# Both key heads' value products in column halves of one bank, with three blocks of the second layer searched in its recurrent half and other job orders

### What does this kernel compute?

```python
sc = jnp.einsum('bthd,bsd->bths', qi, ki_all)
sc = jnp.einsum('bths,bth->bts', jax.nn.relu(sc), w)
sc = jnp.where(admissible[None], sc, -jnp.inf)
vals, idx = lax.top_k(sc, topk)
...
logits = jnp.einsum('bthgd,btshd->bthgs', qg, kg) * (HEAD_DIM ** -0.5)
p = jax.nn.softmax(logits, axis=-1)
o = jnp.einsum('bthgs,btshd->bthgd', p, vg)
...
out = x + jnp.einsum('btm,md->btd', y, w_out)
```

### Which lines change?

It does four things.

- In the attention half the steps go by pairs: both key heads for one block of 128 keys. The value product of head 0 writes partitions 0 to 63 of the bank and that of head 1 partitions 64 to 127, in halves of 256 columns, four matmuls in turn. The values lose their 65th column.
- The sums of the probabilities are formed apart: the exponentials of a block's first pair land in `psum`, those of later pairs are added to it, head 0's on VectorE and head 1's on GpSimd, and 8 matmuls by a column of constants (`sums`) end it. One `out_copy`, one `out_turn` and one `normalise` a block replace two each.
- In the second layer, blocks 2, 5 and 7 are scored, searched and masked in the recurrent half, in slots between its own work; the masks go to memory and are loaded in the attention half. The recurrent half of that layer is written out block by block instead of a loop.
- The order of blocks and the wished places and weights of `plan()` are given for each layer; some of its costs differ. `yt`, `xr` and `oT` have one buffer instead of two, `pt` has four instead of three.

```diff
+FINDS = ((), ((2, 3), (5, 7), (7, 12)))
+FIND_SLOTS = ("early", "turned", "turned", "parts", "gates", "gates", "square", "input", "input", "keys")
...
+URGE_0 = {"SP": 0, "PE": 0, "ACT": 99, "POOL": 0, "DVE": 34}
+URGE_1 = {"SP": 0, "PE": 17, "ACT": 11, "POOL": 9, "DVE": 61}
+ORDER_0 = [1, 0, 3, 8, 12, 13, 9, 7, 15, 10, 11, 14, 16, 4, 6, 5, 2]
+ORDER_1 = [2, 1, 5, 0, 6, 7, 10, 12, 16, 11, 15, 14, 13, 3, 9, 8, 4]
...
-    BLOCKS = [1, 2, 0, 4, 6, 7, 8, 10, 9, 12, 11, 14, 15, 13, NB, 3, 5]
-    FIRST_SEARCHED = [b for b in BLOCKS if (b == NB and PAST + TS > K_S) or (b < NB and (b + 1) * P > K_P)][:2]
+    BLOCKS = [[min(b, NB) for b in order] for order in (ORDER_0, ORDER_1)]
+    FOUND = [[s for s, _ in finds] for finds in FINDS]
...
+            FIND_BANKS = (TR[0], TR[1], OU, TR[0], TR[1], ATT, OU, TR[1])
...
+            scored_in, counted_in, masked_in, tiles_before = {}, {}, {}, [0]
+            for k, (found, first) in enumerate(finds):
+                for i in range(len(find_tiles(k))):
+                    scored_in[first + i] = (k, i)
+                tiles_before.append(tiles_before[-1] + len(find_tiles(k)))
+                b, at = first + len(find_tiles(k)) - 1, FIND_SLOTS.index("square")
+                for i in range(NIT):
+                    counted_in.setdefault((b, FIND_SLOTS[at]), []).append((k, i))
+                    b, at = (b, at + 1) if at + 1 < len(FIND_SLOTS) else (b + 1, 0)
+                masked_in[b + 1 if at else b] = k
...
+                def load_find(k):
+                    found = finds[k][0]
+                    sp.wait_ge(st_ki, 64 * (found + 1))
+                    sp.wait_ge(st_iq, 64 * (found + 1))
+                    sp.wait_ge(st_v, 32 * (found + 1))
+                    wait(sp, find_sem["stored"], 16 * k)
+                    if k == 0:
+                        sp.dma_start(find_pw, c_pow[:, :]).then_inc(find_sem["powers"], 16)
+                    load_find_keys(k, 0)
+                    sp.dma_start(find_q, iq16_d[found, :, :]).then_inc(find_sem["queries"], 16)
+                    sp.dma_start(find_w, iw_d[found, :, :]).then_inc(find_sem["queries"], 16)
...
+                def score(t, *hs):
+                    if scored(t) is None:
+                        return
+                    k, i = scored(t)
+                    wd = find_tiles(k)[i][1]
+                    for h in hs:
+                        bank = FIND_BANKS[h]
+                        if h == 0:
+                            pe.wait_ge(find_sem["keys"], 32 * (tiles_before[k] + i + 1))
+                            pe.wait_ge(find_sem["queries"], 32 * (k + 1))
+                        if h == 2:
+                            pe.wait_ge(sh_ok, 2 * t)
+                            pe.wait_ge(yb_ok, 2 * t)
+                        if h == 5:
+                            pe.wait_ge(ql_ok, t)
+                        if h in (3, 4, 6, 7):
+                            pe.wait_ge(find_sem["added"], tile_no(k, i, {3: 0, 4: 1, 6: 2, 7: 4}[h]))
+                        q = find_q[:, h * P:(h + 1) * P]
+                        mm(bank[:, 0:wd], q, find_keys[:, 0, 0:wd], start=True, stop=False)
+                        mm(bank[:, 0:wd], q, find_keys[:, 1, 0:wd], start=False, stop=True).then_inc(find_sem["scored"], 1)
...
                 def block_of(t, T, par):
                     pe.wait_ge(hTh_ok, t + 1)
                     project(t, T, par, "bqf")
+                    score(t, 1)
...
+                for t in range(1 if finds else NB - 1, NB):
+                    block_of(t, P, t % 2)
...
+                def cut(t, *hs):
+                    for h in hs if scored(t) is not None else ():
+                        k, i = scored(t)
+                        tile = FIND_BANKS[h][:, 0:find_tiles(k)[i][1]]
+                        act.wait_ge(find_sem["scored"], tile_no(k, i, h))
+                        A(tile, tile, ACT.Relu).then_inc(find_sem["cut"], 1)
+                def count(t, slot):
+                    for k, i in counts(t, slot):
+                        W = (finds[k][0] + 1) * P
+                        if i:
+                            act.wait_ge(find_sem["halved"], NIT * k + i)
+                        else:
+                            act.wait_ge(find_sem["bracketed"], k + 1)
+                        A(find_signs[:, 0:W], find_sc[:, 0:W], ACT.Sign, scale=-1.0, bias=find_value("mid"),
+                          accum_out=find_value("cnta")).then_inc(find_sem["counted"], 1)
...
+                    count(t, "early")
+                    cut(t, 0)
...
+                    cut(t, 1, 2, 3, 4)
+                    count(t, "turned")
...
+                def halve(todo):
+                    for k, i in todo:
+                        W, n = (finds[k][0] + 1) * P, NIT * k + i + 1
+                        pool.wait_ge(find_sem["counted"], n)
+                        nc.gpsimd.tensor_scalar(find_value("dlt"), find_value("cnta"), float(W - 2 * K_P), find_stp[:, i:i + 1],
+                                                ALU.is_le, ALU.mult).then_inc(find_sem["stepped"], 1)
+                        pool.wait_ge(find_sem["stepped"], n)
+                        nc.gpsimd.tensor_scalar(find_value("mid"), find_value("mid"), find_value("dlt"), find_stp[:, i + 1:i + 2],
+                                                ALU.add, ALU.subtract).then_inc(find_sem["halved"], 1)
...
+                        dve.wait_ge(find_sem["cut"], n)
+                        if h == 0:
+                            dve.wait_ge(find_sem["queries"], 32 * (k + 1))
+                            V.tensor_scalar(o, src, w1, None, ALU.mult).then_inc(find_sem["added"], 1)
+                        else:
+                            dve.wait_ge(find_sem["added"], n - 1)
+                            V.scalar_tensor_tensor(out=o, in0=src, scalar=w1, in1=o, op0=ALU.mult,
+                                                   op1=ALU.add).then_inc(find_sem["added"], 1)
...
-            pt = sb("pt", [P, 3, 512])
-            oT = sb("oT", [P, 2, 512])
+            yt, xr = sb("yt", [P, D]), sb("xr", [P, D])
+            pt = sb("pt", [P, 4, 512])
+            psum = sb("psum", [P, 2, 2, 512])
+            oT = sb("oT", [P, 512])
...
-                return [(k0, kw, kv) for kv in range(2) for k0, kw in key_blocks(keys_of(j)[1])]
+                return [(k0, kw, kv) for k0, kw in key_blocks(keys_of(j)[1]) for kv in range(2)]
...
+                            job(ADDS[kv], f"add{kv}", j, r, (4.16, 8.6)[ADDS[kv] == "POOL"] * T + 165, wish + WISH["add"] / n, ("exp", j, i),
+                                *([("values", j, 0)] if r == 1 else [(f"add{kv}", j, r - 1)]))
+                        if kv:
+                            job("PE", "values", j, r, 8.0 * T + 20 if T == P else 600, j + WISH["values"] + (i + 1) / n, ("exp", j, i - 1), ("exp", j, i), ("load_v", c, 0),
+                                *([("out_copy", j - 1, 0)] if r == 0 and j else []))
+                    last = n_pairs(j) - 1
+                    job("PE", "sums", j, 0, 8.0 * T + 860, j + WISH["sums"], *([(f"add{kv}", j, last) for kv in range(2)] if last else [("exp", j, 0), ("exp", j, 1)]))
+                    uses_bank["sums", j, 0] = ("invert", j, 0)
+                    job("DVE", "invert", j, 0, 130, j + WISH["invert"], ("sums", j, 0), *([("normalise", j - 1, 0)] if j else []))
...
-                urge = {"SP": 0, "PE": 0, "ACT": 142, "POOL": 203, "DVE": 420}
...
+                def load_mask(j, _):
+                    T, W = queries(j), keys_of(j)[1]
+                    if j >= 3:
+                        sp.wait_ge(s["qkt_ok"], before(j - 2, n_main))
+                        sp.wait_ge(s["max_ok"], before(j - 2, n_qk))
+                    go(mneg[j % 3][0:T, 0:W], m16_d[found.index(seq[j]), 0:T, 0:W], f"b_mk{j % 3}")
...
-                def values(j, i):
+                def values(j, r):
                     c = keys_of(j)[0]
                     T = queries(j)
-                    k0, kw, kv = steps(j)[i]
-                    n = before(j, n_main) + i + 1
-                    if j == 0 and i == 0:
+                    k0, kw, _ = steps(j)[2 * r]
+                    if j == 0 and r == 0:
                         pe.wait_ge(s["b_vp"], 32)
-                    if seq[j] == NB and i == 0:
+                    if seq[j] == NB and r == 0:
                         pe.wait_ge(s["b_vs"], 64)
-                    if k0 == 0 and (j or kv):
-                        pe.wait_ge(s["oT_ok"], 2 * j + kv)
-                    pe.wait_ge(s["exp_ok"], n)
-                    mm(PV[0:HD + 1, 0:4 * T], va[c][0:kw, k0 // P, kv, :], pt[0:kw, (n - 1) % 3, 0:4 * T],
-                       start=(k0 == 0), stop=(k0 + kw == keys_of(j)[1])).then_inc(s["pv_ok"], 1)
-                def out_turn(j, kv):
-                    T = queries(j)
-                    pe.wait_ge(s["oT_ok"], 2 * j + kv + 1)
-                    if kv == 0:
-                        if j >= 1:
```

(111 more changed lines are left out.)

311 lines of the change are left out of this document (213 added, 98 removed).

### What does the profiler show before the change?

The page is one execution under the profiler, slowest core; times in us unless marked ns, Lnnn a source line. Parts: engine busy times, 40 slices in busy tenths (PEclk is TensorE's granted clock), DMA queues, the critical chain, the costliest instruction groups (busy, mean ns, idle before and its releaser), DMA issues. The chain is left out here.

```text
span 3764.6 us, 56941 instructions
## 1 busy us (share of the span) xinstructions
PE 3496.1 (93%) x17512; PEld 1667.6 (44%) x17620; DVE 2624.7 (70%) x6163; ACT 2299.6 (61%) x4386; POOL 976.8 (26%) x1742
## 2 busy tenths in 40 slices
PE   5999999997799999999989999999968999989998
PEld 2555555553233333333445555555523333333344
DVE  7777777776777787766346766666667877868562
ACT  6343433344889999987323333333367999998962
POOL 0001111113754443334001100000146544433330
PEclk8999999998799999999999999999978999999999
DMA  5322222225211110000141111111143111000101
GB/s 198 89 84 84 78 80 82 73 62 142 87 59 41 33 34 28 27 20 28 68 190 32 36 39 37 40 38 40 47 129 95 44 37 36 31 25 25 34 19 37
DMA packets 174156, 226.62 MB, mean 60 GB/s; under 512 B 77542, under 2 KB 114150, under 8 KB 172139
## 3 DMA queue, kind: packets, MB, share of 16 engines
q1 hardware_dynamic: 171882, 220.01, 19.1%
q0 software_dynamic: 1408, 3.96, 0.3%
q10 hardware_dynamic: 640, 0.13, 0.0%
HBM read 146.63 MB, written 77.39 MB: 60 GB/s over the span
## 5 line engine op out<-in xcount | busy, mean ns | idle before, releaser
L504 PE MATMUL PJ<-arena,hTh 128*128 128x512 f16 (+2 forms) x2176 | 809.5, 372 | 17.0 <-DVE arena L1039 17.0
L505 PE MATMUL PJ<-arena,hTh 128*128 128x512 f16 (+2 forms) x2176 | 808.6, 372 | 0.0
L1648 ACT ACTIVATE arena<-arena 128x384 bf16<-128x384 f32 (+9 forms) x480 | 659.0, 1377 | 89.2 <-POOL arena L1708 78.1
L507 PE MATMUL PJ<-arena,hTl 128*128 128x512 f16 (+3 forms) x1904 | 703.0, 369 | 0.0
L1554 PE MATMUL PV<-pt,arena 128*65 128x512 f32 x1088 | 562.3, 603 | 47.8 <-ACT pt L1628 27.3
L1705 POOL TENSOR_SCALAR arena<-arena 128x1 f32<-128x1 f32 (+1 forms) x720 | 290.7, 404 | 939.4 <-ACT arena L1648 936.5
L1628 ACT ACTIVATE pt<-LG 128x512 f32<-128x512 f32 (+1 forms) x612 | 347.1, 589 | 137.3 <-PE LG L1539 93.7
L1708 POOL TENSOR_SCALAR arena<-arena 128x1 f32<-128x1 f32 (+1 forms) x720 | 397.5, 552 | 75.6
L1619 ACT ACTIVATE arena<-AX 128x512 f32<-128x512 f32 (+5 forms) x688 | 346.3, 588 | 46.7 <-PE AX L1510 38.4
L1648 ACT ACTIVATE arena<-sc,arena 128x896 bf16<-128x896 f32 (+4 forms) x240 | 331.5, 1381 | 40.8 <-POOL arena L1708 38.7
L1801 DVE SCALAR_TENSOR_TENSOR arena<-arena 128x512 f32<-128x512 f32 (+5 forms) x406 | 266.5, 693 | 80.4 <-ACT arena L1619 72.6
(11 more groups left out here) (279 smaller groups left out, 6067.7 us busy)
## 6 DMA issues: line engine op xcount, KB each, us to landing
yt<-y_d SPq DMA_DIRECT2D x32, 512.0 KB, 3.6
out<-xr SPq DMA_DIRECT2D x32, 512.0 KB, 2.6
w_stage<-in SPq DMA_DIRECT2D x28, 512.0 KB, 4.1
w_d<-w_stage SPq DMA_DIRECT2D x56, 256.0 KB, 2.3
arena<-w_d SPq DMA_DIRECT2D x14, 1024.0 KB, 11.2
arena<-in SPq DMA_DIRECT2D x36, 256.0 KB, 5.6
x<-in SPq DMA_DIRECT2D x16, 512.0 KB, 4.5
y_d<-ga SPq DMA_DIRECT2D x32, 256.0 KB, 2.0
```

Source lines behind the costliest of these rows:

```text
L504: mm(out, hTh[:, par, c, 0:T], weights(g, c, wh), start=(c == 0), stop=False)
L505: mm(out, hTh[:, par, c, 0:T], weights(g, c, wl), start=False, stop=False)
L507: last = mm(out, hTl[:, par, c, 0:T], weights(g, c, wh), start=False, stop=(c == DC - 1))
L1648: A(signs[p][0:T, 0:W], sc[u % 3][0:T, 0:W], ACT.Sign, scale=-1.0, bias=small[u % 3]["mid"][0:T, :], accum_out=small[u % 3]["cnta"][0:T, : ...
```

### What were the times without the change?

| | |
|---|---|
| median of 3 runs | 3764.61 us (3764.02 to 3766.56) |
| span of the profiled execution | 3764.6 us |
| TensorE matmul busy | 3496.1 us (93%) |
| ScalarE busy | 2299.6 us (61%) |
| VectorE busy | 2624.7 us (70%) |
| GpSimd busy | 976.8 us (26%) |
| `values`, L1554 | 1088 instructions of 128x512, 562.3 us busy |
| `count`, L1648 | 480 and 240 instructions, 659.0 and 331.5 us busy |
| `bisect`, L1705 and L1708 | 720 each, 290.7 and 397.5 us busy |

### What was predicted before the run?

TensorE and ScalarE together were taken to bound the attention halves, TensorE alone the recurrent half. Terms of -50 (first layer), -105 (second) and +25 (recurrent half) gave -130 us: 3635 us, range 3540 to 3725.

### What happened to the run time?

The kernel now needs 0.53% more time.

The kernel after takes 3786.11 us (median of 4 runs, 3780.57 to 3789.5) beside 3765.59 us before (3764.02 to 3767.38): a ratio of 1.0053, 95% interval 1.0039 to 1.0068. It is slower by about 21 us, where 130 us less had been forecast.

A forecast was written before the change was run, and what follows sets the result against it.

The forecast's parts named there:

- The adds are off the bound: Attention halves: 120 full adds a layer each on VectorE and GpSimd don't bound; their hindering the bisection is within the 50.
- 50 us in the first layer from 80 us less of TensorE: First layer: TensorE loses 80 us, ScalarE only about 10 us of copies, so 50 us of gain was taken.
- A pair of heads takes 1.0 us on column halves: Value products: a pair drops from 1.72 to 1.0 us; over 272 full pairs, 196 us less on TensorE.
- The sums, for which no row stood: Sums of probabilities on TensorE: 34 groups guessed at 1.5 us each, adding 50 us.
- The search costs 25 us in the recurrent half: Second layer's recurrent half, TensorE full: moved score matmuls (15 us) and some waits add 25 us.
- 105 us in the second layer, from 95 us less of TensorE and 84 of ScalarE: Second attention half: TensorE and ScalarE both fall by 85 to 95 us; with smaller idle, 105 us gained.
- The strongest way to slower, near 3800 us,: Column halves run serially, TensorE grows 35 us, GpSimd's adds delay bisection rounds: near 3800 us; slower given 0.10.

### Why was the prediction wrong?

The forecast was 3635 us, 130 less than before; the kernel after took 3786 us, 21 more. **The main cause is the adds that replace the values' 65th column.** With both engines' adds cut from 512 columns to one, all waits and the order kept and only one small VectorE operation a block added, the kernel takes 3684 us instead of 3786: they cost 102 us (in the profiled executions 56 in the first attention half and 48 in the second), 67 by GpSimd's and 41 by VectorE's when each is cut alone. That is about five times the loss: with the adds cut the kernel is 82 us faster than before, though its sums are then incomplete. Of the 151 us between forecast and measurement the adds are 102; the other 49 are gains set too high, about 30 us in the first attention half and 20 in the second; the short adds still take 76 us of GpSimd and 51 of VectorE, so a part of that can be theirs.

- *The adds are off the bound; what they do to the bisection is a part of a 50 us gain.* This step failed: it named the way of the loss and priced it near nothing. I had read the bound from busy shares, TensorE 281 and ScalarE 288 of 300 us, and taken VectorE at 229 and GpSimd at 110 as free. But each bisection round needs GpSimd between two counts on ScalarE, each score tile needs VectorE before its buffer is free, and every engine takes its jobs in a fixed order. An add of 1.3 us on GpSimd, or of 0.8 us on VectorE, delays whatever stands behind it: with both engines' adds cut, ScalarE's counts waited 95 us in all for the bisection instead of 137. The adds also slow the other engine's work: accumulations on VectorE take 786 ns and 721 with GpSimd's adds cut; the bisection's two operations take 510 and 625 ns, and 451 and 570 with VectorE's cut. (Before they took 693, 404 and 552 ns; a part of the rise belongs to the new orders, since the old values with search and new orders, without adds, show 718, 434 and 550.)
- *50 us in the first layer from 80 us less of TensorE.* Too much even without the adds: with them cut the first attention half is only 19 us shorter (1026 to 1007); with them it is 37 us longer. TensorE sets only part of the pace: when 64-column products without halves put 70 us more on TensorE in the kernel before, the two attention halves grew by 30 us together, so a microsecond of TensorE is worth less than half a microsecond there. And fewer than 80 us left TensorE: with the 0.09 us that a pair starts late it costs 1.10 us, so that 136 pairs and 17 groups of sums save some 60 us a layer, an estimate from these spacings. TensorE's busy time there fell by 14 us only, and by 39 with the adds cut, while the mean granted clock went from 0.94 to 0.90, that is, a larger part of the stretch at 1.2 instead of 2.4 GHz; the 272 matmuls of one shape that form the logits in both kernels went from 387 to 405 ns in the mean. That the lower clock took the rest of the saving back is argued from these averages; no run shows it by itself.
- *A pair of heads takes 1.0 us on column halves.* Right by the measure used, 1.01 us from its start to the next matmul's instead of twice 0.86; the 0.09 us by which it starts late were not foreseen. The sums, for which no row stood, took 1.78 us a group, not 1.5, which is 10 us more in all.
- *The search costs 25 us in the recurrent half.* Right: 24 us. There TensorE has 16 us more work and stands idle for 8.
- *105 us in the second layer, from 95 us less of TensorE and 84 of ScalarE.* Too much by two thirds: the half became 37 us shorter, and 84 with the adds cut. ScalarE's work did fall by 78 to 81 us, but what it buys hangs on the order. With the old orders and old values the half became 21 us shorter, with an order laid out for it 60 us, and in the kernel after, taking the search out makes it 107 us longer, in an order that was not made for those three searches. Work that leaves the busiest engine does not by itself shorten a stage whose jobs stand in a fixed order.
- *The strongest way to slower, near 3800 us,* was put down to halves that run one after the other and to GpSimd's adds together. The halves did overlap; the adds alone, VectorE's among them, brought the time there. That 3786 us lies near 3800 is luck.
- *The new orders* are no cause of the loss. With the orders of before put back the kernel after takes 3911 us, 125 us more; the adds and sums then stand at places that nobody had laid out, so this is no price of the value part. With the old values and the search the new orders are 44 us worse than the old ones. Each order fits its own work, so parts have to be compared each with an order laid out for it: the search with the old values and a laid-out second layer takes 3730 us, 35 less than before and 56 less than the kernel after. By that measure the column halves with their adds cost 56 us; with the adds cut to one column they are worth 47 (3730 to 3684). Whether an order laid out anew would hide the adds better, and what the single buffers of `yt`, `xr` and `oT` cost, no run shows.

How the hold-up by an add looks, in the timeline of the kernel after (start, us, engine, line; ScalarE, then GpSimd):

```profile
1842.66 0.62 ACT L1943 ACTIVATE arena<-sc,arena 128x384 bf16<-128x384 f32 x1
1843.18 0.19 ACT L1943 ACTIVATION_READ_ACCUMULATOR arena<-sc,arena 128x1 f32 x1
1845.10 0.61 ACT L1943 ACTIVATE arena<-sc,arena 128x384 bf16<-128x384 f32 x1 [1.73 <-POOL arena L2002]
...
1842.86 1.44 POOL L2015 TENSOR_TENSOR psum<-psum,pt 128x512 f32<-128x512 f32 x1 [0.23 <-ACT pt L1924]
1844.28 0.30 POOL L1999 TENSOR_SCALAR arena<-arena 128x1 f32<-128x1 f32 x1
1844.68 0.38 POOL L2002 TENSOR_SCALAR arena<-arena 128x1 f32<-128x1 f32 x1
```

The count is read out at 1843.37 us, but the bisection's first operation starts 0.91 us later, when the add ahead of it on GpSimd has ended; in the round before it started 0.10 us after the readout (1841.45 to 1841.55). So about 0.8 of the 1.73 us for which ScalarE waits for its next count are the add's.

A longer hold-up comes from VectorE (GpSimd, then ScalarE, then VectorE):

```profile
3198.44 0.30 POOL L1999 TENSOR_SCALAR arena<-arena 128x1 f32<-128x1 f32 x1
3198.84 4.62 POOL L2002 TENSOR_SCALAR arena<-arena 128x1 f32<-128x1 f32 x1
...
3203.50 1.58 ACT L1943 ACTIVATE arena<-arena 128x1536 bf16<-128x1536 f32 x1 [3.37 <-POOL arena L2002]
...
3198.95 4.48 DVE L2173 TENSOR_TENSOR_SCAN arena<-arena,ghi 32x2080 f32<-32x2080 bf16 x1
```

A bisection operation of one column, 0.38 us at the median, lasts 4.62 us: until a VectorE scan of 4.48 us that began just after it has ended. ScalarE's next count then waits 3.37 us. The scan is no part of the change and was there before as well (the longest such operation took 4.17 us then); the adds on VectorE, which also read two tensors, are new. The Trainium skill, GPSIMD Engine Reference, section Key points, says that GpSimd shares its SBUF interfaces with VectorE and collides with instructions there that have two SBUF inputs; this trace agrees, with 510 against 451 ns for the same operation with VectorE's adds whole and cut.

Not all of the 102 us go that way: ScalarE's waits for the bisection are 42 us shorter with the adds cut (137 to 95). How much of the 102 is the adds' own time in the queues and how much is the slowing of other work was not separated.

### What carries over to other kernels?

A busy share of a third does not make an engine free: if a chain of short operations passes through it, long ones beside it are paid for on the other engines: here 569 us of adds on two engines that looked free cost 102. Before moving work off the busiest engine, ask which engine's queue takes the work and what waits behind it there. Where the order of jobs is fixed beforehand, compare two versions only with an order laid out for each, and try the parts of a bundle one by one: here one part with its own order gave 35 us and the whole lost 21.

### What did the runs show of the hardware?

- Two float32 products with 64 columns of weights each, on the two column halves, overlap: 1.01 us for a pair, in turn or one head after the other (1.02 us). A 64-column product with no partner takes 1.01 us as well, more than the 0.86 us of one with 65. Pair and single product also start 0.31 us after the 512-column matmul ahead, one with 65 columns 0.22 us. The Trainium skill, TensorEngine Tiling (Array Packing), section Key Properties, says that tiles run independently of each other and that a change of tiling mode drains the engine; the overlap agrees, and the extra 0.15 us behind and 0.09 us ahead would fit such a drain, which no run here shows by itself.
- A GpSimd operation of one column can last as long as a VectorE instruction with two inputs beside it: 4.62 us against 4.48.
- Adds of 128x512 in float32 on GpSimd slow VectorE's work: its adds took 799 ns beside them and 665 with GpSimd's cut to one column.
